# Four weight slices rounded ahead of the phase sines on ScalarE

### What does this kernel compute?

```python
h = rms_norm(x, norm1_g[l])
proj = h @ w_in[l]
ua, qb, kb, vb, qc, kc, vc, gc = jnp.split(proj, SPLIT_POINTS, axis=-1)
ya = s5_mixer(ua, ...)      # a scan over the tokens with complex decay mag * exp(i * angle)
...
x = x + (y.astype(x.dtype) @ w_out[l])
h2 = rms_norm(x, norm2_g[l])
x = x + peer_layer(h2, ...) # scores of 16384 experts, two large products
```

### What was edited?

ScalarE rounds slices 6 to 9 directly after slices 2 to 5, ahead of the first pair of sines. The two pairs of sines then follow one another, and after them the root, as before. No instruction is added or removed.

```diff
             slices_high(range(0, 2))
             transposed_high(V_G1, 0, range(4, KC))
-            slices_high(range(2, 6))
+            slices_high(range(2, 10))
             act.wait_ge(zeros_ready, 2)
             phases(0)
-            slices_high(range(6, 9))
             phases(1)
-            slices_high(range(9, 10))
             root(TT)
             slices_high(range(10, 11))
             act.wait_ge(rx_ready, 1)
```

### What does the profiler show before the change?

How to read it: one execution, slowest core, us unless ns; L and a number is a source line. 1 busy time by engine, 2 the same in 40 slices (tenths; PEclk the granted TensorE clock), 3 DMA queues, 4 the chain that set the end, 5 groups by cost and what they waited for, 6 DMA issues and landing times.

```text
span 968.5 us, 20031 instructions
## 1 busy us (share of the span) xinstructions
PE 926.8 (96%) x5920; PEld 828.8 (86%) x5920; DVE 692.5 (72%) x1496; ACT 528.8 (55%) x1044; POOL 447.8 (46%) x370
## 2 busy tenths in 40 slices
PE   5794999999999999999999999999999999999998
PEld 5553568899999999999999999988888888888886
DVE  7379534202999912688888887788888888888886
ACT  4622555555555455555555555655566555655553
POOL 1779606587888888777777777300000000000000
PEclk9897999999999999999999999999999999999999
DMA  9422222216666666565555555776767677777773
GB/s 332 160 104 87 87 87 90 108 45 217 200 231 225 230 230 208 206 199 194 193 196 194 200 190 194 234 245 239 247 238 243 231 246 236 248 238 244 243 234 134
DMA packets 67435, 191.45 MB, mean 198 GB/s; under 512 B 6480, under 2 KB 8272, under 8 KB 67408
## 3 DMA queue, kind: packets, MB, share of 16 engines
q1 hardware_dynamic: 67408, 191.11, 57.8%
HBM read 173.78 MB, written 17.30 MB: 197 GB/s over the span
## 4 chain that ended last, share of the span: by engine, by line
PE 70%; POOL 14%; issue 7%; DVE 5%; ACT 3%; DMA 0%; POOLq 0%; SPq 0%; DVEq 0%
PE ps L426 21%; PE ps L427 21%; PE ps L428 21%; POOL w_lo L1455 10%; PE ps L666 3%; POOL w_lo L1419 2%; DVE routing L737 2%; PE ps L408 1%; PE ps L521 1%; ACT w_hi L1147 1%; PE ps L392 1%; ACT h_hi L1154 0%; DMA xs<-in_x 0%; DVE small L737 0%; DVE route_t L737 0%
## 5 line engine op out<-in xcount | busy, mean ns | idle before, releaser
L1311 ACT ACTIVATE w_hi<-raw 128x512 fp32r<-128x512 f32 x512 | 308.4, 628 | 137.3 <-PE ps L428 136.2
L1455 POOL TENSOR_TENSOR w_lo<-raw,w_hi 128x512 fp32r<-128x512 f32 x256 | 327.0, 1298 | 81.2 <-ACT w_hi L1311 80.9
L426 PE MATMUL ps<-h_hi,w_hi 128*128 128x256 f32 x1088 | 308.5, 284 | 2.5 <-POOL w_lo L1455 1.1
L427 PE MATMUL ps<-h_lo,w_hi 128*128 128x256 f32 x1088 | 307.9, 283 | 0.0
L428 PE MATMUL ps<-h_hi,w_lo 128*128 128x256 f32 x1088 | 307.8, 283 | 0.0
L737 DVE TENSOR_TENSOR w_lo<-raw,w_hi 128x512 fp32r<-128x512 f32 x256 | 177.4, 693 | 56.9 <-ACT w_hi L1311 41.9
L426 PEld LDWEIGHTS ps<-h_hi,w_hi 128*128 128x128 f32 x1088 | 208.8, 192 | 3.3 <-POOL w_lo L1455 1.3
L427 PEld LDWEIGHTS ps<-h_lo,w_hi 128*128 128x128 f32 x1088 | 208.8, 192 | 0.0
L428 PEld LDWEIGHTS ps<-h_hi,w_lo 128*128 128x128 f32 x1088 | 208.8, 192 | 0.0
L426 PE MATMUL ps<-w_hi,hot_gate 128*128 128x512 f32 x512 | 199.2, 389 | 0.0
L427 PE MATMUL ps<-w_lo,hot_gate 128*128 128x512 f32 x512 | 199.2, 389 | 0.0
(11 more groups left out here) (196 smaller groups left out, 885.2 us busy)
## 6 DMA issues: line engine op xcount, KB each, us to landing
raw<-in_u_t SPq DMA_DIRECT2D x128, 512.0 KB, 3.4
raw<-in_v SPq DMA_DIRECT2D x128, 512.0 KB, 3.4
act_spill<-acts SPq DMA_DIRECT2D x62, 256.0 KB, 2.1
acts<-act_spill SPq DMA_DIRECT2D x62, 256.0 KB, 3.4
routing<-in_w_in SPq DMA_DIRECT2D x5, 2048.0 KB, 9.3
routing<-in_w_out SPq DMA_DIRECT2D x2, 2048.0 KB, 8.2
routing<-in_w_q SPq DMA_DIRECT2D x2, 2048.0 KB, 7.7
xs<-in_x SPq DMA_DIRECT2D x2, 512.0 KB, 4.9
```

What stands on the lines that cost most here:

```text
L426: pe.matmul(dst, s_hi, m_hi, start=first and i == 0, stop=False)
L427: pe.matmul(dst, s_hi, m_lo, start=False, stop=False)
L1311: A.activation(w_hi[:, 2 * (s % 2) + h, :], raw[:, s, h * HALF:(h + 1) * HALF], ACT.Copy)\
L1455: G.tensor_tensor(w_lo[:, slot, :], raw[:, s, h * HALF:(h + 1) * HALF], w_hi[:, slot, :].bitcast(F32), ALU.subtract).then_inc(lo_ready, 1)
```

### How long did it take before?

| what | value |
|---|---|
| median of 3 runs | 970.44 us (970.31 to 973.07) |
| profiled execution | 970.3 us, span 968.5 us |
| TensorE busy | 926.8 us (96%) |
| VectorE busy | 692.5 us (72%) |
| ScalarE busy | 528.8 us (55%) |
| GpSimd busy | 447.8 us (46%) |
| mean granted TensorE clock | 0.986 of full speed |

### What happened to the run time?

The kernel now needs 0.57% more time.

The changed kernel takes 976.86 us (975.76 to 977.11) against 970.4 us before. The ratio is 1.0057, with a 95% interval of 1.0041 to 1.0072. Ratios here are taken over all runs and not from the medians: one of the six runs before, and eight of the 19 beside the last two experiments, took 972.8 to 974.5 us, for a reason that no trace here shows. The span of the profiled execution is 975.1 us, 6.6 us above the 968.5 us of before.

A forecast was written before the change was run, and what follows sets the result against it. Two chains, TensorE's split projection and VectorE's phase turns, were taken to bound the first 46 us, meeting at 45.72. Low clock 2.2 less 0.65 gave about +1.5 on 970.4, so 971.9 us, range 969.8 to 973.9.

The forecast's parts named there:

- VectorE's chain stays, so the sines stay where they are: VectorE's phase turns, which release the second sines at 30.38 us, keep their time; only slice 9's 0.61 us leaves the path.
- GpSimd's own pace of 1.2 us a slice: Slices 6 to 9, no longer waiting behind the sines, take GpSimd about 1.2 us each.
- the 22.5 us it named: GpSimd ends slices 6 to 9 near 22.5 us, and TensorE ends them near 24.
- Slice 9 leaves the path behind the sines, worth 0.61 us: After the second sines, ScalarE no longer rounds slice 9; slice 10 reaches TensorE near 35.8 us instead of 36.45.
- The low clock moves from slices 6 to 8, where it was hidden, to slices 10 and 11, where it isn't, for about 2.2 us: TensorE idles from about 24 to 35.8 us, then runs 4.5 us at 1.2 GHz, losing about 2.2 us.
- What is lost at drive reaches the end: About 1.5 us lost where the chains meet at 45.72 us reaches the end, since what follows waits for VectorE.
- VectorE's later start stretches the next idle time of TensorE, before slice 22, until the clock falls there as well: Strongest way to slower: another 2.2 us lost at slice 22 makes 974.1 us; slower had chance 0.13.
- its own two terms: At the point where the chains meet: 2.2 us lost to the low clock, less 0.65 us gained, about +1.5 us.

The follow-up runs named there:

- the last two experiments: Changed kernel with identity matmuls that fit TensorE's idle time ahead of slices 10 and 22: 974.14 us; the same with GpSimd held back during VectorE's complex product: 972.04 us.

### Why was the prediction wrong: the moved work slowed VectorE?

(Slices are the 128-row weight slices that ScalarE rounds, GpSimd subtracts and TensorE multiplies; drive is the group of matmuls that feeds VectorE, once for each half of the phases; lateness is against the kernel before.)

The main cause of the slower time, 3.0 of the 6.5 us: rounding slices 6 to 9 earlier on ScalarE lets GpSimd subtract them from 17.66 to 22.19 us, exactly where VectorE multiplies its S5 inputs. Four multiplications of 0.42 us grew to 0.85, 0.96, 1.51 and 1.51 us, and the second pair of sines, on which the chain hangs, came at 33.38 instead of 30.38 us. With GpSimd alone held back until these products were done, and ScalarE left as changed, the products took 2.4 us again instead of 5.6, and the kernel took 974.65 us instead of 976.86.

A sign of it stood in the trace before. Slices 6 to 8 took GpSimd 3.65 us beside VectorE's phase turns; at the lengths that such slices have elsewhere in that trace (0.75 us for 256 columns, 1.25 for 512) they would take 2.75. A VectorE operation with two SBUF inputs that ran in that time took 1.39 us instead of 1.22. Here are the rows for four slices of 256 columns, that operation and two slices of 512:

```profile
14.48 2.98 POOL L1419 TENSOR_TENSOR w_lo<-routing,w_hi 128x256 fp32r<-128x256 f32 x4 [0.65 <-ACT w_hi L1147]
...
28.96 1.39 DVE L828 SCALAR_TENSOR_TENSOR routing<-routing 128x1024 f32<-128x1024 f32 x1
...
57.90 2.51 POOL L1419 TENSOR_TENSOR w_lo<-routing,w_hi 128x512 fp32r<-128x512 f32 x2 [1.18 <-ACT w_hi L1147]
```

- **"VectorE's chain stays, so the sines stay where they are": this step failed.** It cost 3.0 us, and it is most of what the forecast of 971.9 us missed. The prediction followed only the waits between the engines; GpSimd and VectorE have no wait on each other here, and each still slowed the other. It took the 3.65 us of slices 6 to 8 in the trace before for GpSimd's own pace of 1.2 us a slice, where a collision was already in it. That GpSimd was done near the 22.5 us it named (at 22.19) was luck: that pace held one collision, and the slices met another.
- **Slice 9 leaves the path behind the sines, worth 0.61 us: right.** From the second sines to slice 10 on TensorE the lateness shrinks from 3.00 to 2.46 us, so 0.54 us came back.
- **The low clock moves from slices 6 to 8, where it was hidden, to slices 10 and 11, where it isn't, for about 2.2 us: right.** TensorE idled 15.0 us ahead of slice 10, then ran 4.9 us at 0.50 of its clock, and the lateness grew from 2.46 to 4.80 us, by 2.3. With the idle time filled by identity matmuls the clock was 1.00 there, and drive came 2.2 us earlier (48.36 instead of 50.52), while slice 10 itself came no earlier.
- **What is lost at drive reaches the end: right.** The lateness of 6.53 us at the second drive is 6.6 us at the end of the span.
- **"VectorE's later start stretches the next idle time of TensorE, before slice 22, until the clock falls there as well": this came true, but was held to be the unlikely side.** The idle time grew from 0.8 to 3.0 us, the clock was 0.54 in the next 3.5 us, and 1.7 us more were lost (2.2 were named). It came with TensorE held up by the first low stretch: VectorE started 0.9 us after GpSimd instead of just ahead of it, and GpSimd was through its six slices in 8.52 us instead of 9.47. That it met fewer of VectorE's operations is how I read this; no run tests it alone. With the first idle time filled the two started nearly together again, and slices 20 and 21 were no longer done early.

The sum as measured is 3.0 - 0.5 + 2.3 + 1.7 = 6.5 us; the prediction had 2.2 - 0.65, so its own two terms were nearly right in size and the 3.0 us were missing. With both causes taken out, GpSimd held back and TensorE kept at the full clock from slice 10 to drive and from slice 22 to the second drive, the kernel took 972.04 us, 1.5 us above the 970.54 us of the kernel before beside it, and 1.2 us of that were fillers that overran.

The Trainium skill, page "SBUF — State Buffer", section "SBUF: two separate sides", states that one of VectorE's pairs of SBUF ports is shared with GpSimd under an exclusive lock: a VectorE operation with two SBUF inputs and a GpSimd operation that reads SBUF exclude one another, and the later one waits for the whole of the earlier. The runs agree. The multiplications that grew have both inputs in SBUF. With GpSimd held back its four slices ran from 20.59 to 25.54 us beside the phase turns. There the operations with an input in PSUM kept their 1.22 us, and the one whose two inputs lie in SBUF, started at 24.33, took 2.30 us and ended 1.1 us after GpSimd's end, which is about its own length. The first operation of that turn also has two inputs in SBUF; it started 0.04 us ahead of GpSimd and kept 1.23 us, while GpSimd's four slices took 4.95 us instead of 4.0 (two of 0.75 us and two of 1.25).

### What carries over to other kernels?

- Work that is moved to an idle engine also moves what waits for it. Ask of each engine further down what it will then run beside, and whether VectorE then reads two inputs from SBUF beside a GpSimd operation that reads SBUF too; compare the length of one instruction beside the other engine and without it, since no wait shows this (here 1.51 us against 0.42).
- When a chain is set by another engine, finishing TensorE's work early can put its idle time right ahead of the work that is critical, and the low clock with it (here 15.0 us of idle time and 2.3 us lost). Where the low stretch falls before and after a change belongs in the sum.

### What was not expected of the hardware?

- The collision more than triples a short operation: 0.42 us to 1.51 us for 256 elements per partition. It slows GpSimd too: slices 6 to 9 took 4.53 us, where two of 0.75 us and two of 1.25 make 4.0.
- An idle time of 3.0 us ahead of the same slice brought the low clock in the changed kernel and in the run with GpSimd held back, and left it at 1.00 in a run whose first idle time was filled too long. In the run with GpSimd held back and fillers that fit, TensorE idled 2.8 us ahead of slice 6, ran slices 6 and 7 at the full clock, and then had 0.50 from 24.0 to 26.8 us, where it delayed nothing. What decides is not shown by these runs. The Trainium skill, page "TensorE: Matmul & The Clock Gate", section "Part 1: The HAM clock gate", has the clock at one of two levels, 1.2 or 2.4 GHz. By that the trace agrees: slices 10 and 11 ran at 0.50 of full speed in the changed kernel and at 1.00 with the fillers.
- A filler matmul of the 128x128 float32 identity shows as two records and takes 0.223 us at the full clock (122 of them, 244 records, held TensorE from 24.32 to 51.48 us).
